# A hybrid attention layer on eight cores: who scales the selected heads, who makes the first low parts, and finer steps at the joins

## The chip, the cores and the metric

The kernel runs on all 8 cores of one Trainium2 chip, as one program with another block of 128 tokens on each core. A core has five engines that run their own instruction streams and meet at semaphores: TensorE (PE in the rows; its weight loads are PEld), VectorE (DVE), ScalarE (ACT), GpSimd (POOL) and SyncE (SP), which issues nearly all DMAs here. The time is that of the slowest core, in microseconds of the device. Two runs of the kernel before took 284.27 and 296.23 us, median 290.25. The execution that was profiled took 287.03 us; the slowest core spanned 285.1 us of it.

## The reference

One decoder layer over 1024 tokens of width 1024. `a = rms_norm(x)`, `proj = a @ w_in`, and 16 heads of width 64: eight heads of native sparse attention (three branches with the same queries: compressed blocks, selected blocks, a window of 512) and eight heads with a window of 128 and sinks. Every score has an ALiBi term. The branch that matters here is the selected one:

```python
    imp = jnp.einsum('bgrtn,nj->bgtj', p_cmp, overlap)
    ...
    _, sel_idx = lax.top_k(score, top_n)
    ...
    return g[..., 0:1] * o_cmp + g[..., 1:2] * o_slc + g[..., 2:3] * o_win
```

and then

```python
        mix = jnp.concatenate([o_nsa, o_swa], axis=-1) @ w_out[i]
        h = h + rms_norm(mix, norm_mix_post[i])
        m = rms_norm(h, norm_mlp_pre[i])
        u = jnp.square(jax.nn.relu(m @ w_up[i]))
        h = h + rms_norm(u @ w_down[i], norm_mlp_post[i])
```

All data are float32.

## The kernel before

**Two parts.** A product that must be near float32 is made of three fast ones: each operand is split into a high part (`w_hi`, a copy to float32r by ScalarE, L1031) and a low part (`w_lo`, operand minus high part, by VectorE in `convert`, L1255, or by GpSimd, L1588), and TensorE adds high*high, low*high and high*low (`three`, L701 to L703). A weight "pair" is 128x1024 numbers, 512 KB: it lands in a `raw` slot, gets its high and low part in one of 8 ring places, and is used by TensorE. A raw slot is free for the next load when the low part of its pair is made; SyncE waits for that (`load`, L640). From the MLP's loads on there are 12 raw slots.

**Stages.** Norm and the first projections; then the attention, which is split in blocks: `swa` (sinks), `cmp` (compressed), `win` (window) and `sel` (selected), each for two head groups of 4 heads, so sel 0 and sel 1 come last. For each head: scores (TensorE, L903 and L904), mask and maximum (`take`, VectorE, L1396), exponential (`exp`, ScalarE, L1138), 1/sum (`post`, VectorE, L1411), scaling by that and the gate (`scale`: GpSimd, L1558; for sel 1 `scale_last`: VectorE, L1458). Then, for each tile of 128 keys ("step"): `turn` (four transposes, L927), `hi` (ScalarE copies PSUM to `pt_hi`), `lo` (VectorE, `pt_lo`, L1466) and `weigh` (the product with the values, L943 and L944). sel 0 and sel 1 have 8 steps each. `project` multiplies the mixed heads by `w_out`: chunks 0 to 7 in three parts (L701), chunks 8 to 15 in plain float32 (L955), 14 records of which end the stage.

**The order** of all this on the engines is made by a planner in the program (`plan`, L445): a list schedule with estimated costs, the dependences (`needs`), a rule that GpSimd and some VectorE instructions exclude each other (`shared`), and a table `later` with a number for each kind of work that shifts its turn. What it gives is fixed when the program is built.

**Join to the MLP.** y, the product, lies in two PSUM banks. ScalarE squares and sums each half (`junk`, L1186), takes the root (L1192), VectorE the reciprocal (L1490) and the diagonal matrix `diag` with it (L1501). TensorE then makes m transposed from x and y: 8 products with the identity, 8 with `diag` (L979), in two halves of 512 columns. ScalarE makes `m_hi` of each half, VectorE `m_lo` (L1504), and the first MLP product U0 may start with the first half. VectorE then makes y normed (L1507), GpSimd adds x to it (`h`, L1598), and three low parts, a sum of squares and a root follow before U0's result can be used. GpSimd also makes `xg` and `gg`, two products with the gains (L1581, L1583), before the join.

**MLP.** 8 steps of `U` (up, 4 pairs) and 8 of `D` (down, 4 pairs), in the order U0 U1 U2 D0 U3 D1 ... U7 D5 D6 D7. After U: relu (ScalarE), square (GpSimd, L1605), `turn_u` (4 transposes, L991), `u_hi`, `u_lo` (L1515), which D reads. ScalarE and VectorE make the parts of the pairs two steps ahead, in program order with the parts of u. For the last square, u 7, the transposes stand behind the second of D6's four pairs, and `u_hi`, `u_lo` behind all weights of D7.

**End.** Root of the sum of squares, y times it plus h in two halves (L1539), each stored by a DMA (L692).

## Time and profile before

| | |
|---|---|
| two runs | 284.27 and 296.23 us, median 290.25 |
| profiled execution | 287.03 us, span of its slowest core 285.1 us |
| spans of the cores | 278.1 to 285.1 us |
| TensorE busy | 262.8 us, 92% |
| VectorE busy | 214.9 us, 75% |
| ScalarE busy | 187.7 us, 66% |
| GpSimd busy | 67.2 us, 24% |
| moved by DMA | 58.90 MB, mean 207 GB/s |

The busy time is a mean over stages with other limits. The span begins with some 45 us in which x and the first weights arrive; from there TensorE is nearly always busy, and what can be gained is where it stands idle, each time for a microsecond or less. Those idle times, and what is queued on VectorE before them, are what to read.

### The profile page before, as it was taken

What the parts mean: (1) busy time and instruction counts of PE and PEld (TensorE: products, weight loads), DVE (VectorE), ACT (ScalarE), POOL (GpSimd) and SP (SyncE); (2) the same over time, 40 slices, a digit from 0 to 9 for tenths busy, and PEclk for the clock granted to TensorE, in tenths of its full rate; (3) what the DMA queues carried; (4) which work ended last, traced back from release to release, by engine and by line L of the source; (5) the groups of instructions that cost most, each with busy time, mean ns of one, the idle gap of its engine ahead of it and who ended that gap; (6) DMA issues with size and microseconds to landing.
All of it is one profiled execution on the core that took longest, in us unless ns stands there. A gap on an engine that the chain in (4) does not pass through costs nothing.

```text
span 285.1 us, 4185 instructions; the slowest of 8 cores (278.1 to 285.1 us)
## 1 busy us (share of the span) xinstructions
PE 262.8 (92%) x1497; PEld 222.4 (78%) x1497; DVE 214.9 (75%) x344; ACT 187.7 (66%) x303; POOL 67.2 (24%) x54
## 2 busy tenths in 40 slices
PE   0899959999999999999989999899999999999992
PEld 0788736999997999997768786578788888888871
DVE  2699779993275768776896974486999999787843
ACT  4798381321294778565798975267998788686831
POOL 0000000000000041216995409961115012020200
PEclk9999995999999999999999999999999999999999
DMA  7999955080837620000169990646999999999801
GB/s 232 277 333 302 290 191 168 5 324 17 283 89 284 223 74 0 3 0 0 54 210 295 309 381 9 222 156 217 274 314 331 338 349 352 322 299 334 328 3 74
DMA packets 17444, 58.90 MB, mean 207 GB/s; under 512 B 2576, under 2 KB 3088, under 8 KB 17296
## 3 DMA queue, kind: packets, MB, share of 16 engines
q1 hardware_dynamic: 17280, 58.50, 61.9%
q10 hardware_dynamic: 144, 0.14, 0.3%
q8 instruction: 12, 0.20, 0.3%
q14 instruction: 8, 0.07, 0.1%
HBM read 58.11 MB, written 0.52 MB: 206 GB/s over the span
## 4 chain that ended last, share of the span: by engine, by line
PE 73%; DVE 12%; DMA 8%; ACT 3%; issue 2%; SPq 1%; DVEq 0%; ACTq 0%
PE psum L701 15%; PE psum L703 15%; PE psum L702 15%; PE psum L786 5%; DMA raw<-weights 5%; PE psum L927 4%; DVE w_lo L1255 4%; DMA raw<-xT 4%; PE psum L904 3%; PE psum L903 3%; PE psum L955 2%; PE psum L943 2%; PE psum L944 2%; DVE sq_sum L1287 2%; PE psum L714 2%
## 5 line engine op out<-in xcount | busy, mean ns | idle before, releaser
L1255 DVE TENSOR_TENSOR w_lo<-raw,w_hi 128x1024 fp32r<-128x1024 f32 (+1 forms) x74 | 91.3, 1276 | 13.9 <-ACT w_hi L1031 13.4
L1031 ACT ACTIVATE w_hi<-raw 128x1024 fp32r<-128x1024 f32 (+1 forms) x84 | 86.0, 1056 | 19.5 <-DMA raw<-weights 15.1
L701 PE MATMUL psum<-w_hi,x_parts 128*128 128x256 f32 (+1 forms) x136 | 40.8, 300 | 0.8 <-DVE w_lo L1255 0.8
L703 PE MATMUL psum<-w_lo,x_parts 128*128 128x256 f32 (+1 forms) x136 | 40.1, 295 | 0.0
L702 PE MATMUL psum<-w_hi,x_parts 128*128 128x256 f32 (+1 forms) x136 | 40.1, 295 | 0.0
L714 PE MATMUL psum<-x_parts,w_hi 128*128 128x512 f32 x64 | 24.0, 471 | 7.1 <-ACT w_hi L1031 6.7
L1605 POOL TENSOR_TENSOR u<-r 128x512 f32<-128x512 f32 x8 | 13.7, 1715 | 61.5 <-ACT r L1227 61.5
L701 PEld LDWEIGHTS psum<-w_hi,x_parts 128*128 128x128 f32 x136 | 25.9, 191 | 1.9 <-DVE w_lo L1255 1.0
L702 PEld LDWEIGHTS psum<-w_hi,x_parts 128*128 128x128 f32 x136 | 25.9, 191 | 0.9
L703 PEld LDWEIGHTS psum<-w_lo,x_parts 128*128 128x128 f32 x136 | 25.9, 190 | 0.6
L701 PE MATMUL psum<-w_hi,u_hi 128*128 128x512 f32 x64 | 25.7, 402 | 0.6 <-DVE u_lo L1515 0.5
L701 PE MATMUL psum<-w_hi,m_hi 128*128 128x512 f32 x64 | 25.1, 392 | 0.6 <-DVE m_lo L1504 0.6
L1588 POOL TENSOR_TENSOR w_lo<-raw,w_hi 128x1024 fp32r<-128x1024 f32 x10 | 24.0, 2440 | 6.4 <-ACT w_hi L1031 6.4
L703 PE MATMUL psum<-w_lo,u_hi 128*128 128x512 f32 x64 | 25.0, 391 | 0.0
L702 PE MATMUL psum<-w_hi,u_lo 128*128 128x512 f32 x64 | 25.0, 390 | 0.0
L703 PE MATMUL psum<-w_lo,m_hi 128*128 128x512 f32 x64 | 25.0, 390 | 0.0
L702 PE MATMUL psum<-w_hi,m_lo 128*128 128x512 f32 x64 | 24.9, 389 | 0.0
L714 PEld LDWEIGHTS psum<-x_parts,w_hi 128*128 128x128 f32 x64 | 13.8, 223 | 11.9 <-ACT w_hi L1031 6.7
L1466 DVE TENSOR_TENSOR pt_lo<-psum,pt_hi 128x512 fp32r<-128x512 f32 x30 | 19.7, 684 | 4.4 <-ACT pt_hi L1031 4.2
L1031 ACT ACTIVATE pt_hi<-psum 128x512 fp32r<-128x512 f32 x30 | 16.8, 598 | 5.5 <-PE psum L927 3.3
L1567 POOL TENSOR_SCALAR p_swa<-p_swa,rgate 128x256 f32<-128x256 f32 x8 | 3.7, 478 | 66.3 <-DVE rgate L1445 66.3
L701 PEld LDWEIGHTS psum<-w_hi,u_hi 128*128 128x128 f32 x64 | 12.0, 188 | 3.5 <-DVE u_lo L1515 1.2
(182 smaller groups left out, 536.6 us busy)
## 6 DMA issues: line engine op xcount, KB each, us to landing
raw<-weights SPq DMA_DIRECT2D x87, 512.0 KB, 9.6
raw<-xT SPq DMA_DIRECT2D x8, 512.0 KB, 12.8
raw<-w SPq DMA_DIRECT2D x8, 512.0 KB, 6.3
gain<-gains SPq DMA_DIRECT2D x1, 1024.0 KB, 7.6
t_d<-consts SPq DMA_DIRECT2D x1, 512.0 KB, 3.7
x_res<-x_own SPq DMA_DIRECT2D x1, 512.0 KB, 15.5
gain_out<-gains SPq DMA_DIRECT2D x1, 512.0 KB, 16.4
out<-y SPq DMA_DIRECT2D x2, 256.0 KB, 2.1
```

What stands on the lines that cost most here:

```text
L701: pe.matmul(dst, a_hi, hi, start=first, stop=False)
L702: pe.matmul(dst, a_lo, hi, start=False, stop=False)
L703: return pe.matmul(dst, a_hi, lo, start=False, stop=last)
L714: return pe.matmul(bank(n).rearrange("p (t q) -> p t q", q=P), w[PLACE[PAIR["Kc", k // 4]]][:].rearrange("p a c -> p (a c)")[:, at:at + P] ...
L786: last = pe.matmul(hidden_sums[kv][:, hh, :, late:late + CMP_PAD], raw[slot][:, at:at + P], zkv[:, 4 * (part % 2) + i, 2 * kv:2 * kv + 2, ...
L903: pe.matmul(dst, q, k_hi[:, tiles, g, :], start=True, stop=False)
L927: last = pe.transpose(bank(TURN_BANK[t])[:, j * P:(j + 1) * P], prob[kind, g][j][:, kt * P:(kt + 1) * P], ident[:])
L1031: copy = lambda dst, src, **kw: act.activation(dst, src, ACT.Copy, **kw)
L1255: TT(w_lo[PLACE[m]][:].rearrange("p a c -> p (a c)")[:, at:], raw[RAW_SLOT[RAW_NO["w", m]]][:, at:], f32(w_hi[PLACE[m]][:]).rearrange("p a ...
L1466: TT(pt_lo[PARTS[t]][:], bank(TURN_BANK[t]), f32(pt_hi[PARTS[t]][:]), ALU.subtract).then_inc(s_lo, 1)
L1588: pool.tensor_tensor(w_lo[PLACE[m]][:].rearrange("p a c -> p (a c)"), raw[RAW_SLOT[RAW_NO["w", m]]][:], w_hi[PLACE[m]][:].rearrange("p a c ...
L1605: pool.tensor_tensor(u[j % 2][:], r[j % 2][:], r[j % 2][:], ALU.mult).then_inc(s_u, 1)
```

## The change

- GpSimd scales all eight selected heads (before: VectorE scaled the four of sel 1), one at a time, and then makes `xg` and `gg`. It makes four low parts, those of the first four pairs of `w_out`.
- VectorE makes the low parts of the first six MLP pairs (before: GpSimd), between the `lo` of sel 0 and sel 1.
- The planner's table of shifts has other numbers, so the order changes in the earlier attention as well.
- The rows m of the MLP are turned and split in four quarters (banks 4 to 7) instead of two halves; y times gain is made as one half before `diag` and two quarters behind it.
- u 7 is turned behind the first pair of D6, and its parts stand ahead of the last pair of D7.
- The result is made and stored in three pieces (512, 256, 256 columns).

The planner's table in the diff stands for all of its numbers with its first line.

```diff
--- before.py
+++ after.py
@@ -58,7 +58,7 @@
 MLP = ["U0", "U1"] + [s for j in range(6) for s in (f"U{j + 2}", f"D{j}")] + ["D6", "D7"]
 N_PAIRS = PAIR_MLP + 4 * len(MLP)
 WHOLE = list(range(PAIR_O + 4, PAIR_MLP))
-BY_POOL = [*range(PAIR_O, PAIR_O + 4), *range(PAIR_MLP, PAIR_MLP + 6)]
+BY_POOL = [*range(PAIR_O, PAIR_O + 4)]
 
 RING = 8
 PLACE = [2, 3, 4, 5, 6, 7, 2, 4, 0, 1, 5, 2, 4, 3, 0, 1] + [0, 1, 2, 3, 4, 5, 4, 5] + [(m - 2) % RING for m in range(PAIR_MLP, N_PAIRS)]
@@ -323,6 +323,7 @@
             return psum[:, n * COLS:n * COLS + width]
 
         pt, ob = [bank(4), bank(5)], [bank(6), bank(7)]
+        m_bank = [bank(4 + q, 2 * P) for q in range(4)]
         sums = bank(SUMS_BANK)
 
 
...
@@ -425,7 +426,7 @@
         TURN_BEFORE, PARTS_BEFORE = before(TURN_BANK), before(PARTS)
 
         LAST = NB - 1
-        SCALES = [(b, None) for b in range(LAST - 1)] + [(LAST - 1, j) for j in range(HPG)]
+        SCALES = [(b, None) for b in range(LAST - 1)] + [(b, j) for b in (LAST - 1, LAST) for j in range(HPG)]
 
         def n_posts(b):
             return {"cmp": 11, "sel": HPG}.get(BLOCKS[b][0], 2)
@@ -436,7 +437,7 @@
 
         def turned_needs(b):
 
-            return SCALED_END[b] + (HPG - 1 if b == LAST - 1 else 0)
+            return SCALED_END[b] + (HPG - 1) * (b - LAST + 2 if b >= LAST - 1 else 0)
 
 
         N_EARLY, N_AHEAD = 6, RING + 1
@@ -450,17 +451,21 @@
                 "PE": {"weigh": range(len(STEPS)), "turn": range(len(STEPS)), "scores": range(len(ITEMS)),
                        "turn_keys": range(len(TURNED)), "piece": range(len(PIECES)), "project": range(len(PROJECT))},
                 "DVE": {"lo": range(len(STEPS)), "out_mix": CLOSES, "post": posts, "a_lo": range(len(TURNED)), "keys_lo": range(len(TURNED)),
-                        "scale_last": range(HPG), "take": range(len(ITEMS))},
+                        "take": range(len(ITEMS)),
+                        "w_lo": [m for m in EARLY if m not in BY_POOL]},
                 "ACT": {"hi": range(len(STEPS)), "out_copy": CLOSES, "out_hi": CLOSES[:2], "a_hi": range(len(TURNED)),
                         "keys_hi": range(len(TURNED)), "exp": range(len(ITEMS)), "w_hi": EARLY},
-                "POOL": {"scale": SCALES, "out_lo": CLOSES[:2], "w_lo": EARLY, "gain_product": range(2)},
+                "POOL": {"scale": SCALES, "out_lo": CLOSES[:2], "pool_lo": BY_POOL, "gain_product": range(2)},
                 "SP": {"load": [*EARLY[:FEW], "t_d", *EARLY[FEW:FEW + 4], "gain", *EARLY[FEW + 4:], "x"]},
             }
-            later = {"turn_keys": -286, "keys_hi": -59, "keys_lo": -24, "scores": -177, "weigh": -152, "hi": 26, "post": -143, "project": -136, "out_copy": 352,
...
+            later = {"turn_keys": -164, "keys_hi": -411, "keys_lo": -531, "scores": -212, "weigh": -104, "hi": -280, "post": -140, "project": -10, "out_copy": -579,
...
             engine_of = {w: e for e, ws in lists.items() for w in ws}
             end_of = lambda b: STEP_END[NO[b]] - 1
+
+            def low(m):
+                return "pool_lo" if m in BY_POOL else "w_lo", m
 
             def needs(what, n):
                 if what == "scores":
...
@@ -602,6 +605,7 @@
 
 
         N_OUTER = 4
+        STORED = [slice(0, COLS), slice(COLS, COLS + 256), slice(COLS + 256, D_MODEL)]
         BEGIN = {("x", 0): COLS, ("w", 0): FIRST_W}
         PREPARE = []
         for item in RAW[:RAW_NO["x", OWN] + 1]:
@@ -687,10 +691,10 @@
 
             sp.wait_ge(s_tr, STEP_END[NO["sel", 0]])
             sp.dma_start(gain_out[:], gains[:, 2, :]).then_inc(s_last_gain, 16)
-            for c in range(2):
-                sp.wait_ge(s_o, c + 1)
-                sp.dma_start(out[:, c * COLS:(c + 1) * COLS], y[:, c * COLS:(c + 1) * COLS]).then_inc(s_out, 16)
-            sp.wait_ge(s_out, 32)
+            for n, cols in enumerate(STORED):
+                sp.wait_ge(s_o, n + 1)
+                sp.dma_start(out[:, cols], y[:, cols]).then_inc(s_out, 16)
+            sp.wait_ge(s_out, 16 * len(STORED))
 
 
         @block.tensor
...
@@ -971,13 +973,13 @@
 
             pe.wait_ge(s_pre, 2)
             for part, (src, diagonal) in enumerate(((xg, ident), (yg, diag))):
-                for c in range(2):
+                for q in range(4):
                     if part:
-                        pe.wait_ge(s_yg, c + 1)
+                        pe.wait_ge(s_yg, max(2, q + 1))
                         pe.wait_ge(s_dg, 1)
-                    for j in range(4):
-                        last = pe.matmul(pt[c][:, j * P:(j + 1) * P], src[:, (4 * c + j) * P:(4 * c + j + 1) * P], diagonal[:],
-                                         start=(part == 0 and j == 0), stop=(part == 1 and j == 3))
+                    for j in range(2):
+                        last = pe.matmul(m_bank[q][:, j * P:(j + 1) * P], src[:, (2 * q + j) * P:(2 * q + j + 1) * P], diagonal[:],
+                                         start=(part == 0 and j == 0), stop=(part == 1 and j == 1))
                     if part:
                         last.then_inc(s_mt, 1)
 
@@ -985,8 +987,6 @@
                 pe.wait_ge(s_u, j + 1)
                 if j >= 2:
                     pe.wait_ge(s_ul, j - 1)
-                else:
-                    pe.wait_ge(s_ml, j + 1)
                 for f in range(4):
                     last = pe.transpose(pt[j % 2][:, f * P:(f + 1) * P], u[j % 2][:, f * P:(f + 1) * P], ident[:])
                 last.then_inc(s_ut, 1)
@@ -1000,8 +1000,8 @@
                     for k in range(KD):
                         if k % 2 == 0:
                             pe.wait_ge(*lo_ready(m0 + k // 2))
-                        if j == 0 and k % 4 == 0:
-                            pe.wait_ge(s_ml, k // 4 + 1)
+                        if j == 0 and k % 2 == 0:
+                            pe.wait_ge(s_ml, k // 2 + 1)
                         last = three(bank(2 + j % 2), m_hi[:, k, :], m_lo[:, k, :], m0 + k // 2, k % 2, k == 0, k == KD - 1)
                         if k in (1, 3, 5):
                             last.then_inc(s_used, 1)
@@ -1016,7 +1016,7 @@
                             for c in range(2):
                                 last = three(ob[c], u_hi[j % 2][:, f, :], u_lo[j % 2][:, f, :], m0 + f, c, j == 0 and f == 0, False)
                             last.then_inc(s_used, 1)
-                            if j == 6 and f == 1:
+                            if j == 6 and f == 0:
                                 turn_u(7)
                     else:
                         for c in range(2):
@@ -1195,9 +1195,9 @@
                 act.wait_ge(s_y, c + 1)
                 row_squares(c, bank(c))
             root(0)
-            for c in range(2):
-                act.wait_ge(s_mt, c + 1)
-                copy(m_hi[:, 4 * c:4 * c + 4, :].rearrange("p k q -> p (k q)"), pt[c]).then_inc(s_mh, 1)
+            for q in range(4):
+                act.wait_ge(s_mt, q + 1)
+                copy(m_hi[:, 2 * q:2 * q + 2, :].rearrange("p k q -> p (k q)"), m_bank[q]).then_inc(s_mh, 1)
             for m in range(PAIR_MLP + N_EARLY, PAIR_MLP + N_AHEAD):
                 convert(m)
             for c in range(2):
@@ -1217,7 +1217,7 @@
                 j = int(name[1:])
                 m = PAIR_MLP + 4 * n + RING
                 for p in range(4):
-                    if p == 2 and name == "D6":
+                    if p == 3 and name == "D5":
                         turned_u_hi(7)
                     if p == (0 if name == "U0" else 3) and name[0] == "U":
 
...
@@ -1476,8 +1470,8 @@
                 last.then_inc(s_om, 1)
 
             for what, n in ORDER["DVE"]:
-                {"take": score_item, "post": post, "scale_last": scale_last, "lo": turned_lo, "out_mix": mixed_add,
-                 "a_lo": a_lo, "keys_lo": selected_lo}[what](n)
+                {"take": score_item, "post": post, "lo": turned_lo, "out_mix": mixed_add,
+                 "a_lo": a_lo, "keys_lo": selected_lo, "w_lo": convert}[what](n)
 
 
             def first_half(n):
@@ -1492,17 +1486,18 @@
 
             half = [slice(0, COLS), slice(COLS, D_MODEL)]
             dve.wait_ge(s_pre, 2)
-            for c in range(2):
-                dve.wait_ge(s_ss, c + 1)
-                if c == 0:
-                    first_half(0)
-                TT(yg[:, half[c]], bank(c), gg[:, half[c]], ALU.mult).then_inc(s_yg, 1)
+            dve.wait_ge(s_ss, 1)
+            first_half(0)
+            TT(yg[:, half[0]], bank(0), gg[:, half[0]], ALU.mult).then_inc(s_yg, 2)
             row_rstd(0)
             TS(diag[:], ident[:], stat[:, 0:1], None, ALU.mult).then_inc(s_dg, 1)
-            for c in range(2):
-                dve.wait_ge(s_mh, c + 1)
-                TT(m_lo[:, 4 * c:4 * c + 4, :].rearrange("p k q -> p (k q)"), pt[c],
-                   f32(m_hi[:, 4 * c:4 * c + 4, :]).rearrange("p k q -> p (k q)"), ALU.subtract).then_inc(s_ml, 1)
+            for q in range(2):
+                TT(yg[:, COLS + 256 * q:COLS + 256 * (q + 1)], bank(1)[:, 256 * q:256 * (q + 1)], gg[:, COLS + 256 * q:COLS + 256 * (q + 1)],
+                   ALU.mult).then_inc(s_yg, 1)
+            for q in range(4):
+                dve.wait_ge(s_mh, q + 1)
+                TT(m_lo[:, 2 * q:2 * q + 2, :].rearrange("p k q -> p (k q)"), m_bank[q],
+                   f32(m_hi[:, 2 * q:2 * q + 2, :]).rearrange("p k q -> p (k q)"), ALU.subtract).then_inc(s_ml, 1)
             for c in range(2):
                 STT(y[:, half[c]], bank(c), stat[:, 0:1], gain[:, 0, half[c]], ALU.mult, ALU.mult).then_inc(s_yn, 1)
             for m in range(PAIR_MLP + N_EARLY, PAIR_MLP + N_AHEAD):
...
@@ -1535,8 +1530,8 @@
                 TT(y[:, half[c]], ob[c], gain_out[:, half[c]], ALU.mult).then_inc(s_yl, 1)
             row_rstd(2)
             dve.wait_ge(s_yl, 2)
-            for c in range(2):
-                STT(y[:, half[c]], y[:, half[c]], stat[:, 2:3], h[:, half[c]], ALU.mult, ALU.add).then_inc(s_o, 1)
+            for cols in STORED:
+                STT(y[:, cols], y[:, cols], stat[:, 2:3], h[:, cols], ALU.mult, ALU.add).then_inc(s_o, 1)
 
 
         @block.gpsimd
...
```

On GpSimd, around the selected heads. Before (`p_sel_161` to `_164` are the heads of sel 0, `w_lo_113`, `_114`, `_107` to `_110` the ring places of the first six MLP pairs, and the row ahead is the last pair of `w_out`):

```order
L1588 TENSOR_TENSOR w_lo_110<-raw_83,w_hi_102 128x1024
L1558 TENSOR_SCALAR p_sel_161<-p_sel_161,rgate,gate 128x1024
...
L1558 TENSOR_SCALAR p_sel_164<-p_sel_164,rgate,gate 128x1024
L1588 TENSOR_TENSOR w_lo_113<-raw_84,w_hi_105 128x1024
L1581 TENSOR_TENSOR xg<-x_res,gain 128x1024
L1583 TENSOR_TENSOR gg<-gain 128x1024
L1588 TENSOR_TENSOR w_lo_114<-raw_85,w_hi_106 128x1024
...
L1588 TENSOR_TENSOR w_lo_110<-raw_86,w_hi_102 128x1024
L1598 TENSOR_TENSOR h<-y,x_res 128x512 x2
```

And of the change (`p_sel_165` to `_168` are the heads of sel 1):

```order
L1583 TENSOR_TENSOR w_lo_110<-raw_83,w_hi_102 128x1024
L1569 TENSOR_TENSOR qa<-mixed,qa 128x2x128
L1553 TENSOR_SCALAR p_sel_161<-p_sel_161,rgate,gate 128x1024
...
L1553 TENSOR_SCALAR p_sel_168<-p_sel_168,rgate,gate 128x1024
L1576 TENSOR_TENSOR xg<-x_res,gain 128x1024
L1578 TENSOR_TENSOR gg<-gain 128x1024
L1593 TENSOR_TENSOR h<-y,x_res 128x512 x2
```

The four heads of sel 1 came in, six low parts went out, and the low part of the second sink group (`qa`) stands behind the pairs of `w_out` instead of ahead of the last window scaling.

On VectorE, over the sixteen steps of sel 0 and sel 1. Before (`pt_lo` is the `lo` of a step):

```order
L1466 TENSOR_TENSOR pt_lo_191<-psum,pt_hi_184 128x512
L1458 TENSOR_SCALAR p_sel_166<-p_sel_166,rgate,gate 128x1024
L1466 TENSOR_TENSOR pt_lo_188<-psum,pt_hi_181 128x512
L1458 TENSOR_SCALAR p_sel_167<-p_sel_167,rgate,gate 128x1024
L1466 TENSOR_TENSOR pt_lo_189<-psum,pt_hi_182 128x512
L1466 TENSOR_TENSOR pt_lo_190<-psum,pt_hi_183 128x512
L1466 TENSOR_TENSOR pt_lo_191<-psum,pt_hi_184 128x512
L1458 TENSOR_SCALAR p_sel_168<-p_sel_168,rgate,gate 128x1024
L1475 TENSOR_TENSOR mixed_sel<-psum,mixed 64x256 x2
```

Of the change, the last of these steps up to the join:

```order
L1460 TENSOR_TENSOR pt_lo_189<-psum,pt_hi_182 128x512
L1255 TENSOR_TENSOR w_lo_108<-raw_82,w_hi_100 128x1024
L1460 TENSOR_TENSOR pt_lo_190<-psum,pt_hi_183 128x512
L1460 TENSOR_TENSOR pt_lo_191<-psum,pt_hi_184 128x512
L1255 TENSOR_TENSOR w_lo_109<-raw_83,w_hi_101 128x1024
L1469 TENSOR_TENSOR mixed_sel<-psum,mixed 64x256 x2
L1255 TENSOR_TENSOR w_lo_110<-raw_86,w_hi_102 128x1024
L1480 TENSOR_SCALAR stat<-ss 128x1
```

The scalings left VectorE; the fourth low part stands ahead of the last two `lo`, the fifth ahead of the mixing of sel 1, the sixth behind it. The first three stand behind the `lo` of step 4 of sel 0 and of steps 0 and 1 of sel 1.

At the join, also on VectorE. Before:

```order
L1486 TENSOR_SCALAR stat<-ss 128x1
L1499 TENSOR_TENSOR yg<-psum,gg 128x512 x2
L1490 RECIPROCAL stat<-std 128x1
L1501 TENSOR_SCALAR diag<-ident,stat 128x128
L1504 TENSOR_TENSOR m_lo<-psum,m_hi 128x512 x2
L1507 SCALAR_TENSOR_TENSOR y<-psum,stat,gain 128x512 x2
```

And of the change:

```order
L1480 TENSOR_SCALAR stat<-ss 128x1
L1491 TENSOR_TENSOR yg<-psum,gg 128x512
L1484 RECIPROCAL stat<-std 128x1
L1493 TENSOR_SCALAR diag<-ident,stat 128x128
L1495 TENSOR_TENSOR yg<-psum,gg 128x256 x2
L1499 TENSOR_TENSOR m_lo<-psum,m_hi 128x256 x4
L1502 SCALAR_TENSOR_TENSOR y<-psum,stat,gain 128x512 x2
```

The second half of `yg` moved behind `diag`, and `m_lo` is four instructions.

## Rows read from the trace of the kernel before

**Rows 1.** Page, part 1: busy us (share of the span) xinstructions of each engine.

```profile
PE 262.8 (92%) x1497; PEld 222.4 (78%) x1497; DVE 214.9 (75%) x344; ACT 187.7 (66%) x303; POOL 67.2 (24%) x54
```

**Rows 2.** The cores: span and mean granted TensorE clock.

```profile
core 5: 278.1 us, clock 0.997
...
core 7: 285.1 us, clock 0.987
```

**Rows 3.** Waits of PE, core 7: us in total, times, longest.

```profile
PE psum L943 <- DVE pt_lo L1466: 1.0, 2, 0.7
...
PE psum L701 <- DVE u_lo L1515: 0.5, 1, 0.5
```

**Rows 4.** Timeline, DVE, end of the window heads: start, length, engine, line, operation.

```profile
127.31 1.88 DVE L1447 TENSOR_TENSOR rgate<-rgate,gate 128x4 f32<-128x4 f32 x1
```

**Rows 5.** Timeline, POOL, DVE and PE, between sel 0 and sel 1.

```profile
159.46 0.81 DVE L1458 TENSOR_SCALAR p_sel<-p_sel,rgate,gate 128x1024 f32<-128x1024 f32 x1
159.62 2.90 POOL L1588 TENSOR_TENSOR w_lo<-raw,w_hi 128x1024 fp32r<-128x1024 f32 x1 [6.07 <-ACT w_hi L1031]
161.00 2.07 DVE L1458 TENSOR_SCALAR p_sel<-p_sel,rgate,gate 128x1024 f32<-128x1024 f32 x1
163.72 0.50 PE L943 MATMUL psum<-pt_hi,v 128*128 128x512 f32 x1 [0.67 <-DVE pt_lo L1466]
```

**Rows 6.** Lines by form: count, then busy us, mean ns of one.

```profile
L1255 DVE TENSOR_TENSOR w_lo<-raw,w_hi 128x1024 fp32r<-128x1024 f32 x73 | 90.4, 1281 | 13.9 <-ACT w_hi L1031 13.4
...
L1588 POOL TENSOR_TENSOR w_lo<-raw,w_hi 128x1024 fp32r<-128x1024 f32 x10 | 24.0, 2440 | 6.4 <-ACT w_hi L1031 6.4
...
L1558 POOL TENSOR_SCALAR p_sel<-p_sel,rgate,gate 128x1024 f32<-128x1024 f32 x4 | 5.3, 1373 | 0.0
```

**Rows 7.** Stretches: length, busy us (instructions) of each engine, clock, DMA share, GB/s.

```profile
160.00:175.00 15.00, 14.33 (x80) 11.68 (x79) 11.37 (x17) 12.86 (x21) 7.07 (x3) 1.00 0.73 269
```

**Rows 8.** Timeline, POOL: the first gain product.

```profile
170.44 2.39 POOL L1581 TENSOR_TENSOR xg<-x_res,gain 128x1024 f32<-128x1024 f32 x1 [7.93 <-DMA x_res<-x_own]
```

**Rows 9.** Timeline, all engines, the join to the MLP.

```profile
175.16 11.57 POOL L1588 TENSOR_TENSOR w_lo<-raw,w_hi 128x1024 fp32r<-128x1024 f32 x5
...
182.27 0.29 ACT L1192 ACTIVATE std<-ss,stat 128x1 f32<-128x1 f32 x1
183.06 1.44 DVE L1501 TENSOR_SCALAR diag<-ident,stat 128x128 f32<-128x128 f32 x1
184.65 2.02 PE L979 MATMUL psum<-diag,yg 128*128 128x128 f32 x16 [1.35 <-DVE diag L1501]
185.82 0.60 ACT L1031 ACTIVATE m_hi<-psum 128x512 fp32r<-128x512 f32 x1 [3.25 <-PE psum L979]
186.45 0.69 DVE L1504 TENSOR_TENSOR m_lo<-psum,m_hi 128x512 fp32r<-128x512 f32 x1 [1.94 <-ACT m_hi L1031]
187.28 0.47 PE L701 MATMUL psum<-w_hi,m_hi 128*128 128x512 f32 x1 [0.61 <-DVE m_lo L1504]
187.95 1.40 DVE L1507 SCALAR_TENSOR_TENSOR y<-psum,stat,gain 128x512 f32<-128x512 f32 x2
```

**Rows 10.** Timeline of core 4, DVE, the same instruction there.

```profile
179.31 0.40 DVE L1501 TENSOR_SCALAR diag<-ident,stat 128x128 f32<-128x128 f32 x1
```

**Rows 11.** Timeline, DVE and PE, the start of D7.

```profile
273.12 0.68 DVE L1515 TENSOR_TENSOR u_lo<-psum,u_hi 128x512 fp32r<-128x512 f32 x1
...
273.86 0.50 PE L701 MATMUL psum<-w_hi,u_hi 128*128 128x512 f32 x1
```

**Rows 12.** Waits of PE on core 1.

```profile
PE psum L701 <- DVE u_lo L1515: 2.1, 2, 1.3
```

**Rows 13.** Timeline, ACT: the last weight pair's high part.

```profile
270.89 1.06 ACT L1031 ACTIVATE w_hi<-raw 128x1024 fp32r<-128x1024 f32 x1 [0.19 <-DMA raw<-weights]
```

**Rows 14.** Page, part 2: mean busy share of the 16 DMA engines, 40 slices.

```profile
DMA  7999955080837620000169990646999999999801
```

**Rows 15.** Page, part 6: DMA issues, count, KB each, median us from issue to landing.

```profile
out<-y SPq DMA_DIRECT2D x2, 256.0 KB, 2.1
```

More of the change, by code:

```diff
@@ L526, in needs @@
                         return [("take", len(ITEMS) - 1), ("out_mix", CLOSES[PROJECT[n][1] // 2])]
-                    return [("take", len(ITEMS) - 1), ("out_lo", CLOSES[PROJECT[n][1] // 2]), ("w_lo", PAIR_O + n // 2)]
+                    return [("take", len(ITEMS) - 1), ("out_lo", CLOSES[PROJECT[n][1] // 2]), low(PAIR_O + n // 2)]
                 if what == "w_hi":
@@ L1523, in _ @@
                         turned_u_lo(j - 1)
-                    if p == 2 and name == "D6":
+                    if p == 3 and name == "D5":
                         turned_u_lo(7)
```

27 lines of the change are left out of this document (9 added, 18 removed).

## The prediction

> **What bounds the kernel now.** I read the page's busy times first: TensorE works 262.8 us of the span, 92% [rows 1]. Most of the rest is the start, where x and the first weights arrive and which the change leaves alone. So from about 45 us on the kernel is bound by TensorE, and the change takes no work from it: it has the same products and transposes. What can be won is idle time of TensorE, and I list it from its waits and the timeline. There are few such places: 1.0 us in two waits for the `lo` of a step [rows 3], one of them 0.67 us long [rows 5], so the other is about 0.35 us; 1.35 us for `diag` and 0.61 us for the first half of m [rows 9]; 0.5 us for the low part of the first u [rows 3]; and a short one at the start of D7 [rows 11]. Against these stands what the change puts on VectorE. The cores are the last view: they end between 278.1 and 285.1 us [rows 2], and since the slowest is the time, I work with core 7 and its own places.
>
> **The change, part by part.**
>
> *Scalings of sel 1 to GpSimd.* VectorE loses four instructions, 0.81 us where nothing disturbs them, but one of them took 2.07 us: it started at 161.00 while GpSimd was inside a low part (159.62 to 162.52), and ended right behind that. The `lo` behind it was late and TensorE idled 0.67 us [rows 5]. In the change GpSimd has no low part there. It scales the eight heads at 1.31 us each (5.25 us busy for four) [rows 6]. By the rows before, sel 0 could be scaled from about 147 us, the last pair of `w_out` being ready a little earlier in the new order, with waits for the sums of heads 1 to 3; so sel 0 is done near 154, sel 1 near 159. Sel 1's transposes are issued near 160.5 by the new order. That is 1.5 us of cover; without it each 1.31 us scaling would be seen in full. Term: -0.7.
>
> *The six low parts on VectorE.* On GpSimd one took 2.44 us, on VectorE 1.28 us in the mean [rows 6] and some 1.2 us alone. VectorE was busy 11.37 of the 15 us from 160 to 175 [rows 7]. It gets 6 x 1.2 = 7.2 us and loses 4 x 0.8 = 3.2 us, less the 1.3 us that one scaling lost in waiting. Only five of the six stand ahead of the mixing of sel 1, so the stretch (three of the four scalings lie in it) comes to about 11.4 + 6.0 - 2.4 - 1.3 = 13.7 of 15 us. It fits, if nothing blocks. Each `lo` takes 0.6 us for 0.9 us of TensorE's work, and there are three-part projections of 0.68 us between the steps, so a low part of 1.2 us is absorbed over two or three steps; the first four stand behind the `lo` that are due next. Bounds: 0 if all are absorbed, and 5 x 1.2 = 6.0 us if each is seen in full. I take 0, by rows 7. What they trigger: their raw slots come free some 10 us earlier, and SyncE issues five loads near 165 to 178 us that before came at 177 to 187, behind the load of x's own rows in the queue and at a time with DMA engines idle. They cost nothing.
>
> *One lock.* The row at 161.00 shows that such VectorE work and a GpSimd instruction on the same data memory run one after the other. The fourth low part, by my count due at about 170.8, can meet `xg`, which started at 170.44 when x landed and took 2.39 us [rows 8]. I put this at 0 in the sum, since on most cores x lands a little later relative to the attention, and keep it as a rival. The Trainium skill (SBUF — State Buffer, Who interferes with whom) has this as an exclusive lock: of a VectorE instruction with two inputs in this memory and a GpSimd instruction that reads it, the one that issues second is blocked until the first has finished. By that rule, which speaks against this part of the change, the sum would be the first rival's.
>
> *Earlier order.* At 127.31 an instruction on 4 columns took 1.88 us, behind GpSimd's mask [rows 4], and the following `lo` was late: the 0.35 us wait. In the new order more pieces of the key projection stand between the last window scores and that `weigh`. Bounds: -0.5 and, as it moves every wait of this part, +0.5. I take -0.3.
>
> *`diag`.* ScalarE's root ended at 182.56; `diag` began at 183.06 and took 1.44 us [rows 9], against 0.40 us on core 4 [rows 10]. On core 7 it fell inside GpSimd's five low parts, 175.16 to 186.73 [rows 9]. In the change GpSimd has nothing there, and `yg`'s second half no longer stands ahead of the reciprocal. So `diag` is ready near 183.2, and TensorE's part starts right behind its products with the identity, which end at 183.3. Bounds: 184.65 - 183.2 = 1.45 and, if `diag` still takes 0.4 us, 1.2. Term: -1.3.
>
> *Quarters.* A half reached ScalarE 1.17 us after TensorE's part began (184.65 to 185.82), its high part took 0.60, its low part 0.69 [rows 9]. A quarter is ready 0.5 us sooner, and for its parts I take 0.4 and 0.42 us (half the columns would be 0.30 and 0.35, no saving 0.60 and 0.69). Then U0 can start 1.7 us after the part began, and TensorE itself is busy until 1.9: the wait of 0.61 us goes. But what is late next is the chain through y: y was begun 3.30 us after the part began (187.95), now at about 2.9, behind the fourth quarter. From y on the chain is VectorE's and unchanged, up to the low part of the first u, for which TensorE already waits 0.5 us [rows 3]. So the gain at D0 is y's 0.4 us, not 0.6, and the wait there grows by 0.2. If the quarters save nothing in length it is nearly 0. Term: -0.4.
>
> *u 7.* On core 7 its low part was made at 273.12 to 273.80 and D7 began at 273.86 [rows 11], so it waited for it, some 0.2 us by TensorE's pace; on core 1 the same place holds up to 1.3 us [rows 12]. Now it is turned one pair sooner, 6 products of 0.23 us, and its parts pass the last pair of D7, which is needed three pairs later. Term: -0.2.
>
> *Stores.* The last one is half as large but there are three of them to issue one after the other, and one took 2.1 us to land [rows 15]. Bounds -0.3 and +0.3; I take 0.
>
> Sum: -0.7 - 0.3 - 1.3 - 0.4 - 0.2 = -2.9 us. The profiled execution took 287.0 us, which makes **284.1 us**, 1.0% less. That execution stands 3.2 us below the median of the runs shown (290.25) and 2.8 us above the faster of them.
>
> **The rivals.**
>
> *The lock is met.* `xg` is under way when the fourth low part is due; it waits to 172.83, ends near 174, and the last two `lo` behind it come 1.2 us late, with TensorE waiting. Against it: it needs x to land in a gap of about 2 us. For it: on core 7, the slowest, it did. 284.1 + 1.2 = 285.3 us.
>
> *Weights become the bound.* The MLP starts 2.7 us sooner, but the DMA engines are full over most of the MLP [rows 14], and on core 7 the last pair's high part already waited for its load (270.89) [rows 13]; it was needed behind three groups of three products after D7's start, 273.86 + 3 x 0.7, at about 275.9. If the loads do not move with it, the gain ahead of the MLP is given back: 287.0 us less 0.2 is 286.8. Against it: the loads are released by low parts, which move too, and five of them leave ahead of time.
>
> *VectorE becomes the bound* (slower). In the selected steps the low parts stand ahead of `lo`, VectorE has 13.7 us of work in 15 by my own count, and with the two gain products in its way (2 x 2.39) it has more than fits. All five seen in full, 6.0 us, and one such block, 2.4 us, give 284.1 + 8.4 = 292.5 us; it decides from 2.9 us of new waits on, at which the gain is gone. Against it: the 3.6 us of free time in rows 7.
>
> *A shorter start.* Core 7 ends 7 us behind core 5 [rows 2], mostly from the start. An execution without that lateness has a slowest core some 3 us earlier: 281.1 us. The faster of the two runs shown speaks for it, and nothing in the change.
>
> *It moves no wait*, because the places named are covered by others: 287.0 us; I see nothing for it, as TensorE's waits name exactly what is moved.
>
> **How the numbers follow.** Forecast 0.41, lock 0.18, weights 0.09, VectorE 0.08, shorter start 0.22, nothing moved 0.02. The range takes the forecast, the lock, the shorter start with its term bounds (281.1 - 1.3 = 279.8) and the weights with 1.5 us of the unfavourable bounds (288.3): **279.8 to 288.3**. Over 2% (5.7 us, below 281.3) is about what a measurement of this kernel can tell from no change. Faster by that: most of the shorter start, and a little of the forecast, 0.25. Slower by that (above 292.8): the upper half of the VectorE case, 0.05. Within 2%: 0.70.
>
> **What would show it.** In TensorE's waits: the 0.67 us wait gone and no new one for `lo` of sel 1's last two steps (if there is one, of 1 us or more, the lock was met); `diag` near 0.2 to 0.4 us on every core and no wait ahead of its part above 0.2 us; U0 without a wait and the wait before D0 at 0.6 to 0.8 us; no wait at D7. GpSimd's scalings done by 160 us. New waits of TensorE for `lo` in sum above 2.9 us, or for low parts of D6 and D7 late in the MLP, would make the forecast wrong.

## The result

Eleven runs of the changed kernel took 280.83 us in the median (279.62 to 298.66), ten of the kernel before 289.96 us (284.04 to 299.1). Each kernel has some executions, 294.9 us and more, in which a die runs at a lower clock; without them the ratio is 0.9865, with a 95% interval of 0.984 to 0.989: 1.35% faster, some 3.8 us. By the 2% rule that is no change; the forecast was 1.0%. The profiled execution took 280.28 us, with a span of 278.4 us on its slowest core, core 1. From the page after, part 1 (answers rows 1), and from the view of the cores (rows 2):

```profile
PE 259.5 (93%) x1497; PEld 220.5 (79%) x1497; DVE 218.8 (79%) x350; ACT 187.4 (67%) x305; POOL 58.9 (21%) x52
```

```profile
core 0: 277.1 us, clock 0.994
core 1: 278.4 us, clock 0.997
...
core 4: 275.4 us, clock 0.997
```

The slowest and the fastest core now lie 3.0 us apart (7.0 in rows 2). TensorE's waits on core 1, us in total, times, longest:

```profile
PE psum L705 <- issue: 1.4, 1, 1.4
PE psum L945 <- DVE pt_lo L1460: 1.2, 1, 1.2
PE psum L705 <- DVE u_lo L1510: 0.9, 1, 0.9
```

The waits for `diag` and for the first part of m are gone. The one for the first u grew from 0.5 (rows 3) to 0.9. And there is a wait for a `lo` of 1.2 us that is not one of the two of rows 3.

To compare kernels without the luck of the start, I read the start of fixed instructions from each core's timeline and take differences, in one profiled execution of each kernel. C is the last record of the compress product, S of the last scores, W of the last weighing, P of the last plain projection, D the first with `diag`, then U0, y (on VectorE), D0, D7, M the last matmul record, E the end. In each cell the lowest and highest core, and the median in brackets:

| | before | changed | forecast |
|---|---|---|---|
| start to C | 85.6 to 91.9 (87.5) | 85.7 to 87.2 (86.8) | none |
| C to S | 56.30 (56.30) | 55.71 (55.71) | -0.3 |
| S to W | 26.93 (26.93) | 26.00 to 27.82 (26.10) | -0.7 |
| W to P | 5.82 (5.82) | 5.80 to 5.86 (5.81) | 0 |
| P to D | 2.69 to 4.65 (3.97) | 2.31 (2.31) | -1.3 |
| D to y | 3.29 to 4.62 (3.30) | 2.82 (2.82) | -0.4 |
| y to D0 | 17.39 to 17.68 (17.40) | 17.39 (17.39) | 0 |
| D0 to D7 | 68.33 to 70.23 (68.63) | 68.31 to 68.35 (68.32) | -0.2 |
| D7 to M | 5.21 to 5.39 (5.35) | 5.21 (5.21) | 0 |
| M to E | 5.83 to 5.98 (5.85) | 5.90 to 6.39 (6.15) | 0 |
| C to E | 192.3 to 196.2 (193.7) | 189.7 to 191.4 (189.9) | -2.9 |

Behind C the median core won 3.8 us and the worst core 4.8 us. Core 7, on which the forecast was made, went from 193.15 to 189.98, which is 3.2 us. In this execution of the changed kernel few cores met a wait that other executions have on more of them (below), so the median here is a lucky one.

The join, from TensorE's timeline on core 1 after (rows 9 before):

```profile
176.66 1.95 PE L981 MATMUL psum<-ident,xg 128*128 128x128 f32 x16
178.54 2.02 PE L981 MATMUL psum<-diag,yg 128*128 128x128 f32 x16
180.32 0.48 PE L705 MATMUL psum<-w_hi,m_hi 128*128 128x512 f32 x1
```

and VectorE's there:

```profile
178.10 0.29 DVE L1493 TENSOR_SCALAR diag<-ident,stat 128x128 f32<-128x128 f32 x1
178.31 0.75 DVE L1495 TENSOR_TENSOR yg<-psum,gg 128x256 f32<-128x256 f32 x2
179.67 1.77 DVE L1499 TENSOR_TENSOR m_lo<-psum,m_hi 128x256 fp32r<-128x256 f32 x4 [0.62 <-ACT m_hi L1031]
```

`diag` took 0.29 us (1.44 in rows 9; 0.285 to 0.289 on all eight cores) and no row of TensorE has idle time ahead of it. A quarter of `m_lo` takes 0.44 us (1.77 for four; I took 0.42).

The new wait, from the timelines of core 1 after, GpSimd, VectorE and TensorE:

```profile
165.31 2.40 POOL L1576 TENSOR_TENSOR xg<-x_res,gain 128x1024 f32<-128x1024 f32 x1 [12.03 <-DMA x_res<-x_own]
165.71 3.07 DVE L1255 TENSOR_TENSOR w_lo<-raw,w_hi 128x1024 fp32r<-128x1024 f32 x1
168.71 1.27 DVE L1460 TENSOR_TENSOR pt_lo<-psum,pt_hi 128x512 fp32r<-128x512 f32 x2
169.44 0.50 PE L945 MATMUL psum<-pt_hi,v 128*128 128x512 f32 x1 [1.17 <-DVE pt_lo L1460]
```

and of core 2 of the same execution:

```profile
165.33 1.21 DVE L1255 TENSOR_TENSOR w_lo<-raw,w_hi 128x1024 fp32r<-128x1024 f32 x1
165.95 2.83 POOL L1576 TENSOR_TENSOR xg<-x_res,gain 128x1024 f32<-128x1024 f32 x1 [13.04 <-DMA x_res<-x_own]
166.46 1.28 DVE L1460 TENSOR_TENSOR pt_lo<-psum,pt_hi 128x512 fp32r<-128x512 f32 x2
```

and of core 0:

```profile
161.77 2.41 POOL L1576 TENSOR_TENSOR xg<-x_res,gain 128x1024 f32<-128x1024 f32 x1 [9.89 <-DMA x_res<-x_own]
164.12 2.41 POOL L1578 TENSOR_TENSOR gg<-gain 128x1024 f32<-128x1024 f32 x1
164.28 3.33 DVE L1255 TENSOR_TENSOR w_lo<-raw,w_hi 128x1024 fp32r<-128x1024 f32 x1
```

This is the rival of the lock, met on some cores and not on others. On core 1 x's rows landed 0.4 us before the fourth low part was due: it took 3.07 us instead of 1.21, and the last two `lo` stood behind it. On core 2 VectorE was first, and it was GpSimd's product that became longer, 2.83 us, which cost nothing. On core 0 x had landed 2.5 us before, and the low part waited for the second product, `gg`, which stands right behind the first: so the low part can be held up when x lands anywhere in the 4.8 us before it is due, and not only in the 2.4 us of `xg`. From S to W core 1 took 27.58 us, core 0 27.82, core 6 26.83; the five others 26.0 to 26.2. By the Trainium skill's rule in the prediction (SBUF — State Buffer, Who interferes with whom) the one that issues second is blocked until the other has finished: cores 1 and 2 agree with it, in the two directions.

How often the lock is met can be read from four more executions, of variants below that leave everything up to W as it is in the changed kernel (m in halves, two stores, u 7 as before, first square sooner). From S to W their medians over the cores are 27.33, 27.13, 27.02 and 26.52 us, where this one has 26.10. Over the 40 cores of the five executions it is 26.0 to 27.9 us, 26.89 in the mean, and 24 of them lose 0.6 us or more against 26.00. The kernel before has 26.93 on all eight.

### The profile page after: what moved, and what is told of

Read it like the earlier page. It is cut to its first block, busy times and chain, and to the rows that moved or that the text cites. A ratio compares the mean times of both kernels' runs of the same rounds, so it can differ in the third digit from the quotient of the medians.

```text
span 278.4 us, 4194 instructions; the slowest of 8 cores (275.4 to 278.4 us)
## 1 busy us (share of the span) xinstructions
PE 259.5 (93%) x1497; PEld 220.5 (79%) x1497; DVE 218.8 (79%) x350; ACT 187.4 (67%) x305; POOL 58.9 (21%) x52
## 4 chain that ended last, share of the span: by engine, by line
PE 71%; DVE 13%; DMA 9%; ACT 3%; issue 3%; SPq 1%; DVEq 0%; ACTq 0%
PE psum L705 14%; PE psum L707 14%; PE psum L706 14%; DVE w_lo L1255 7%; PE psum L790 5%; DMA raw<-xT 4%; DMA raw<-weights 4%; PE psum L929 4%; PE psum L907 3%; PE psum L908 3%; PE psum L957 2%; PE psum L945 2%; PE psum L946 2%; PE psum L710 2%; DVE sq_sum L1287 1%
## 5 line engine op out<-in xcount | busy, mean ns | idle before, releaser
L1255 DVE TENSOR_TENSOR w_lo<-raw,w_hi 128x1024 fp32r<-128x1024 f32 (+1 forms) x80 | 101.8, 1308 | 11.3 <-ACT w_hi L1031 10.6
L718 PE MATMUL psum<-x_parts,w_hi 128*128 128x512 f32 x64 | 22.2, 440 | 8.8 <-ACT w_hi L1031 8.3
L718 PEld LDWEIGHTS psum<-x_parts,w_hi 128*128 128x128 f32 x64 | 12.6, 205 | 12.6 <-ACT w_hi L1031 8.3
L1269 DVE SCALAR_TENSOR_TENSOR x_parts<-raw,first_w,x_parts 128x1024 fp32r<-128x1024 f32 (+1 forms) x9 | 10.4, 1161 | 6.8 <-ACT x_parts L1031 6.7
```

Source lines behind the costliest of these rows:

```text
L718: return pe.matmul(bank(n).rearrange("p (t q) -> p t q", q=P), w[PLACE[PAIR["Kc", k // 4]]][:].rearrange("p a c -> p (a c)")[:, at:at + P] ...
L1255: TT(w_lo[PLACE[m]][:].rearrange("p a c -> p (a c)")[:, at:], raw[RAW_SLOT[RAW_NO["w", m]]][:, at:], f32(w_hi[PLACE[m]][:]).rearrange("p a ...
L1269: return STT(x[:, own, 1, i, :], tiles(raw[RAW_SLOT[RAW_NO["x", i]]][:, first:end]), gain_k[:, i:i + 1], f32(x[:, own, 0, i, :]), ALU.mult ...
```

## The experiments

Each of these experiments is one profiled execution (the last has more runs); its stages are given as in the table, median over the eight cores (lowest to highest), and compared with the changed kernel unless said otherwise. Their times (279.3 to 283.5 us, one run each, and a second of 294.8 for the kernel before with one `lo` moved) carry the luck of the start and decide nothing.

**m in halves.** The changed kernel, with the join's two parts, `m_hi`, `m_lo` and `yg`'s second half as halves:

```diff
-                for q in range(4):
+                for c in range(2):
...
-            for q in range(4):
-                dve.wait_ge(s_mh, q + 1)
-                TT(m_lo[:, 2 * q:2 * q + 2, :].rearrange("p k q -> p (k q)"), m_bank[q],
+            for c in range(2):
+                dve.wait_ge(s_mh, c + 1)
+                TT(m_lo[:, 4 * c:4 * c + 4, :].rearrange("p k q -> p (k q)"), pt[c],
```

> The changed kernel with m turned and split in two halves of 512 columns again (the second half of y times gain stays behind the diagonal matrix). From the start of TensorE's part with diag to U0's first product: 1.78 us in the changed kernel, 2.63 before. Theory of the prediction (the quarters shorten the join, but the chain through y decides): U0 comes back to about 2.6, a wait of 0.6 us, y from 2.82 to 3.2 to 3.3 us behind that start, and D0 later by only 0.4 to 0.5 us against the changed kernel. Rival (U0's start decides the MLP): D0 and the end move by the full 0.85 us. Rival (the gain at the join is only that of diag): nothing moves.

Measured: D to U0 2.63 us on all cores (1.78), U0 to y 0.66 (1.04), so y 3.30 us behind D (2.82), y to D0 17.40, P to D 2.31. U0 comes 0.85 us later, D0 only 0.47. The chain through y decides, and the 0.38 us more that U0 won are waited off at D0.

**Low parts back on GpSimd.**

```diff
+        ORDER["DVE"] = [x for x in ORDER["DVE"] if x[0] != "w_lo"]
+        first = ORDER["POOL"].index(("gain_product", 0))
+        ORDER["POOL"][first:] = [("pool_lo", PAIR_MLP), ("gain_product", 0), ("gain_product", 1)] + [("pool_lo", m) for m in BY_POOL[5:]]
```

> The changed kernel with the low parts of the first six MLP pairs back on GpSimd, behind the eight scalings (one ahead of the two gain products, five behind), all other work in the changed order. Theory (GpSimd's low parts held diag up): from the last plain projection record to the diag part, 2.31 us on all cores in the changed kernel, comes back to 2.7 to 4.7 us, with another number on each core, and diag to 0.4 to 2.4 us; no wait of TensorE for a lo of sel 1 (0 to 1.6 us in the changed kernel). Rival (the order around the reciprocal was what gained at the join): diag stays at 0.29 us and the stretch near 2.3 us. Rival (VectorE's load matters): the selected steps get shorter on all cores, below 26.0 us from the last score to the last weighing.

Measured: P to D 3.37 us (2.51 to 3.87), another number on each core; S to W 26.00 on all eight; y to D0 18.0 us on five cores (17.39); C to E 191.1 (189.9). On its slowest core, core 7, GpSimd's and VectorE's timelines:

```profile
173.66 11.66 POOL L1586 TENSOR_TENSOR w_lo<-raw,w_hi 128x1024 fp32r<-128x1024 f32 x5
...
179.74 0.96 DVE L1496 TENSOR_SCALAR diag<-ident,stat 128x128 f32<-128x128 f32 x1
```

So the five low parts are what stood in `diag`'s way, and the order around the reciprocal is the small part of it: P to D less the length of `diag` is 2.29 us on every core before, and 2.02 to 2.03 here as in the change, so it gives 0.27 us. The rest is `diag` itself, 0.48 to 1.85 us here (0.40 to 2.36 before, 0.29 in the change). On the five cores the low parts also hold back `h`, GpSimd's next work (on core 7 it starts at 185.28, right behind them), which is the 0.6 us at D0. And S to W is 26.00 with and without low parts on VectorE (core 7 of the changed kernel: 26.01): apart from the lock their 7.2 us cost TensorE nothing, as the sum had it. With the scalings on GpSimd, and its low parts there too, S to W is 0.93 us shorter than before: the move of the scalings is worth that, the rest of the new order included.

**Sel 1 scaled by VectorE.**

```diff
+        ORDER["POOL"] = [x for x in ORDER["POOL"] if x[0] != "scale" or x[1][0] != LAST]
+        for j, behind in enumerate([("post", (LAST, 1)), ("post", (LAST, 3)), ("lo", 18), ("lo", 19)]):
+            ORDER["DVE"].insert(ORDER["DVE"].index(behind) + 1, ("scale_last", j))
```

> The changed kernel with the four heads of sel 1 scaled by VectorE again, between its lo (behind the second and fourth reciprocal and behind the lo of steps 2 and 3 of sel 0), with the low parts of the MLP still on VectorE. Theory (VectorE has no room for both): 4 x 0.8 us more on VectorE between 150 and 165 us, scalings held up behind GpSimd's of sel 0 (1.2 us each), and from the last score to the last weighing 0.7 to 2.5 us more than the 26.0 to 27.8 of the changed kernel. Rival (only the lock with GpSimd's low part made the wait of 0.67 us before): 26.0 us as in the changed kernel, since GpSimd has no low part there.

The text says behind which instructions; the second scaling stands behind the fourth reciprocal. Measured: S to W 27.99 us (27.25 to 28.70), at least 1.25 more than 26.00 on every core, with the lock on top on some; C to E 192.3. From VectorE's timeline of its slowest core, core 7:

```profile
151.82 0.79 DVE L1468 TENSOR_SCALAR p_sel<-p_sel,rgate,gate 128x1024 f32<-128x1024 f32 x1
152.53 1.28 DVE L1476 TENSOR_TENSOR pt_lo<-psum,pt_hi 128x512 fp32r<-128x512 f32 x2
153.73 0.80 DVE L1468 TENSOR_SCALAR p_sel<-p_sel,rgate,gate 128x1024 f32<-128x1024 f32 x1
...
155.05 0.80 DVE L1468 TENSOR_SCALAR p_sel<-p_sel,rgate,gate 128x1024 f32<-128x1024 f32 x1
```

Three of the four scalings are at their undisturbed 0.8 us here, as GpSimd has no low part at that time (the first took 1.33 us, next to a scaling of GpSimd), and still they cost: right behind the last two, TensorE's transposes of sel 1 wait for a `lo`, 0.62 to 0.65 and 0.22 to 0.24 us on every core. So with the six low parts VectorE has no room for the scalings. (In the new order sel 1's first transposes come sooner than before, which also makes late scalings dearer; this run doesn't separate the two. Nor does it show what the scaling that was blocked for 2.07 us in the kernel before cost there by itself: no run has the scalings on VectorE with neither kind of low part near them.)

**The fourth low part behind the last `lo`.**

```diff
+        move("DVE", ("w_lo", PAIR_MLP + 3), ("w_lo", PAIR_MLP + 4))
```

> The changed kernel with the fourth low part on VectorE moved behind the last lo of sel 1 (one instruction moved, nothing else). Theory (the fourth part waits for GpSimd's gain product where x lands just before it, and the last two lo wait behind it): no wait of TensorE for a lo on any core, 26.0 us from the last score to the last weighing on all eight cores (26.0 to 27.8 in the changed kernel), the slowest core 1.0 to 1.8 us shorter behind the compress product (191.4 in the changed kernel, 190.0 then). Rival (late exponentials or loads made the wait): it stays on some cores. The mixing of sel 1 may come 0.2 to 0.4 us later without a wait.

Measured: S to W 26.00 on all eight cores, so the wait was this lock. But W to P became 5.80 to 9.80 us (5.81), and C to E 190.7 (189.5 to 193.7), worse than what it mends. From core 6, VectorE's and GpSimd's timelines:

```profile
167.92 4.82 DVE L1261 TENSOR_TENSOR w_lo<-raw,w_hi 128x1024 fp32r<-128x1024 f32 x2
172.77 0.87 DVE L1475 TENSOR_TENSOR mixed_sel<-psum,mixed 64x256 f32<-64x256 f32 x2
...
165.99 2.38 POOL L1582 TENSOR_TENSOR xg<-x_res,gain 128x1024 f32<-128x1024 f32 x1 [12.77 <-DMA x_res<-x_own]
168.33 3.32 POOL L1584 TENSOR_TENSOR gg<-gain 128x1024 f32<-128x1024 f32 x1
```

The two engines take turns: low part, `gg`, low part, and the mixing of sel 1, on which the last projections wait, stands behind all of it. My 0.2 to 0.4 us for that counted one blocked instruction; two low parts in a row wait twice.

**Two stores.** `STORED` with two halves:

> The changed kernel with the result made and stored in two halves again. From the last matmul record to the end: 5.85 us (5.83 to 5.98 over the cores) before, 6.15 (5.90 to 6.39) in the changed kernel. Theory (the third piece costs more in issue and in the multiply-add than the smaller last store saves): back to 5.85, 0.3 us less than the changed kernel, other stages as there. Rival (the end varies with the memory, not with the pieces): 5.9 to 6.4, spread over the cores as in the changed kernel.

Measured: M to E 5.86 us (5.83 to 6.08) against 6.15 (5.90 to 6.39). The other stages are as in the changed kernel but for S to W, which is 27.13 us as five cores lost 0.9 us or more by the lock. The third piece costs 0.3 us.

**The kernel before, one `lo` moved.**

```diff
+        move("DVE", ("lo", 3), ("post", (4, 0)))
```

> The kernel BEFORE with one instruction of VectorE moved: the lo of the last sink step ahead of the four small instructions of the window heads, one of which waited 1.9 us behind GpSimd's mask. From the compress product to the last score: 56.30 us before, 55.71 in the changed kernel, on every core. Theory (that blocked instruction is the whole of the 0.59 us that the changed order wins): 55.7 to 55.8 us with the old order otherwise. Rival (the new order of scores and key pieces wins it): stays at 56.3, or becomes longer because the window heads' scaling starts 0.7 us later.

Measured: C to S 55.66 us on all cores (55.66 to 55.67), against 56.30 before and 55.71 in the change, with S to W at 26.9 as before. On core 1 the blocked instruction (1.88 us in rows 4) is still there, with the `lo` now ahead of it:

```profile
122.95 0.68 DVE L1472 TENSOR_TENSOR pt_lo<-psum,pt_hi 128x512 fp32r<-128x512 f32 x1
123.56 0.17 DVE L1449 RECIPROCAL rgate<-den 128x4 f32<-128x4 f32 x1
123.76 1.28 DVE L1453 TENSOR_TENSOR rgate<-rgate,gate 128x4 f32<-128x4 f32 x1
```

One instruction moved gives all that the new table of shifts gives in this stage.

**The first square's parts sooner.**

```diff
-                    if name[0] == "U" and j and p == 3:
+                    if name[0] == "U" and j and p == (1 if j == 1 else 3):
                         turned_u_lo(j - 1)
```

and `turned_u_hi(0)` on ScalarE at the same place.

> The changed kernel with the parts of the first square, u 0, two pairs sooner on ScalarE and VectorE (behind the first of U1's converts instead of the third). From y to D0: 17.39 us in the changed kernel, with a wait of TensorE of 1.07 us for that low part. Theory (the wait is the place of the low part in VectorE's queue and nothing else): the wait goes, y to D0 16.3 to 16.5 us, and all that follows comes 0.9 to 1.1 us sooner, D0 to D7 stays at 68.3. Rival (weights or VectorE bound the MLP): D0 sooner but D0 to D7 grows by as much, the end where it was.

Measured: y to D0 16.72 us on all cores (17.39), 0.67 us less, where the theory had 0.9 to 1.1. No core waits for the low part of u 0 any more (the changed kernel waits 0.9 us in its rows); what is late next is the square itself, on GpSimd, for which the transposes of u 0 wait 0.25 to 0.29 us on all eight cores:

```profile
PE psum L991 <- POOL u L1602: 0.3, 1, 0.3
```

D0 to D7 is 68.31 in the median, but 70.10 on one core, where TensorE waits 1.5 us for a `u_lo` at D6.

**Fourth and fifth low part behind the mixing.**

> The changed kernel with the fourth and the fifth low part moved behind the mixing of sel 1, ahead of the sixth. Moving only the fourth behind the last lo took the wait from the weighings to the projections, where the mixing stood behind two low parts that alternated with GpSimd's two products. Theory (what waits behind a blocked low part is what counts): 26.0 us from the last score to the last weighing and 5.8 from there to the last projection record on all eight cores (26.0 to 27.8 and 5.8 in the changed kernel). The three low parts take 3.6 us from about 172 to 175.7 us and the join's first instruction is due at 176: the join stays at 2.31 us, or grows by up to 0.5 where GpSimd's product still runs. Rival (there is no room left ahead of the join): 1 us or more there.

Its edit is two moves, of `PAIR_MLP + 3` and `PAIR_MLP + 4`, ahead of `PAIR_MLP + 5`. Measured: S to W 26.00, W to P 5.80 and P to D 2.31 on all eight cores; C to E 190.05 (189.5 to 190.5), where the changed kernel has up to 191.4. From VectorE's timeline of its slowest core:

```profile
170.63 0.87 DVE L1476 TENSOR_TENSOR mixed_sel<-psum,mixed 64x256 f32<-64x256 f32 x2 [2.32 <-ACT mixed L1038]
171.53 3.50 DVE L1262 TENSOR_TENSOR w_lo<-raw,w_hi 128x1024 fp32r<-128x1024 f32 x3
174.95 0.15 DVE L1487 TENSOR_SCALAR stat<-ss 128x1 f32<-128x1 f32 x1
```

There was just room: the three end where the join begins. Against the one execution in the table the median does not move, as most of its cores had not met the lock; the worst core does. Against the 26.89 us that the five executions with the lock have in the mean, S to W is 0.9 us shorter.

**u 7 as before.** Turned behind D6's second pair, its parts behind all of D7's weights:

> The changed kernel with the last square, u 7, turned behind D6's second pair again and its parts behind all weights of D7. From D0 to D7: 68.33 to 70.23 us over the cores before (median 68.6), 68.31 to 68.35 in the changed kernel, and 68.32 or less in most cores of its variants so far. Theory (the parts of u 7 wait behind the last pair's load): 68.5 to 70 us again, on most cores above 68.4, with a wait of TensorE for that low part at D7. Rival (the freed raw slots and earlier loads keep D7 fed, the place of u 7 does nothing): 68.3 us on nearly all cores.

Measured: D0 to D7 68.42 us (68.31 to 69.21), D7 to M 5.35 (5.21), together 0.24 us more in the median. TensorE waits for u 7's low part at D7 on two of the eight cores, 0.23 and 0.74 us; in the kernel before on four, 0.27 to 1.27 us. The theory has its sign, but not its size, and it is not shown: with the new place single cores wait there too (0.80 us on core 7 with sel 1 on VectorE), D0 to D7 reaches 69.3 us in two other variants, and the last experiment, which has the new place, comes to the same 68.41 and 5.35 us in the median. What the kernel before lost there (up to 70.23) is therefore not the place of u 7 alone. That late loads are the rest, and that the sooner loads of the change keep them in time, was not tried apart.

**Three edits together.** The two moves, two stores, the first square sooner:

> The changed kernel with three edits together: fourth and fifth low part behind the mixing of sel 1, result made and stored in two halves, parts of the first square two pairs sooner. Taken from the single runs: 1.1 us (median over the cores of the changed kernel against 26.0, up to 1.9 on the slowest) for the first, 0.3 us for the second, 0.67 us for the third: 188.9 to 189.3 us behind the compress product on most cores where the changed kernel has 189.7 to 191.4. Theory (each edit takes away a wait that ends last): 278.8 to 279.8 us in fast executions, 1.6 to 2.0% under the kernel before, where the changed kernel is 1.35% under it. Rival (the loads bound the end of the MLP, which the third edit reaches sooner): D0 to D7 above 68.4 us on several cores, and 280 us or more.

Measured: 278.83 us in the median (277.66 to 280.18, 6 runs), ratio to the kernel before 0.9802 (0.9763 to 0.9842), so 2.0% faster than it, with an interval that leaves open whether it is over 2%, and about 0.6% faster than the change (0.9802 against 0.9865; the intervals just touch). C to E is 189.0 us, but on core 0, the slowest, 191.4, of which D0 to D7 is 70.66. Its page, part 2:

```profile
PE   0989999999999999999989999999999999999791
...
DMA  6999983565476420000599992547999999999602
```

and TensorE's wait there:

```profile
PE psum L712 <- DVE u_lo L1519: 1.9, 2, 1.5
```

The rival may hold in part: single cores lose at the end of the MLP what they won ahead of it, here 1.5 us at D6 and 0.4 at D7 in waits for parts of u that stand behind weights, with the DMA engines full. But the kernel before had 70.23 on one core too, and that the sooner start of D0 is what brings it here is not shown.

## Why the prediction was right, and where a step was off

The direction, the time's range and the size class came out: 1.35% measured where 1.0% was forecast. One step failed, the lock, and the profiled time met the range by another case than the forecast. Step by step:

- **Scaling of sel 1 on GpSimd**, -0.7: 26.93 to 26.00 where nothing else interferes, -0.93 (S to W with the low parts back on GpSimd and the scalings left there). That VectorE has no room for them now is shown by putting them back (+1.25 us or more); that the blocked scaling was the whole of the loss before is argued from rows 5. The prediction's 1.31 us for a scaling on GpSimd is 1.37 in the mean of rows 6, and it took 1.2; neither changes the term.
- **Low parts on VectorE**, 0: right (26.00 with and without them), apart from the lock.
- **One lock**, put at 0 and kept as a rival with 0.18: this step failed. It was met with loss on three of eight cores, the slowest among them, and cost 0.8 to 1.8 us there where I had 1.2; over the five executions it is 24 of 40 cores, up to 1.9 us, and 0.89 us in the mean of all 40 (26.89 against 26.00). That takes back nearly all of the 0.93 us of the scalings. I had argued that x mostly lands later and must land in a gap of about 2 us; but `gg` follows `xg` at once, so the gap is 4.8 us. The term should have been about +0.9 in the mean of the cores, and more for the slowest.
- **Earlier order**, -0.3: -0.59, and one `lo` is all of it. I read the wait as the idle time shown, 0.35 us; by the start of instructions TensorE lost 0.6.
- **`diag`**, -1.3: -1.42 on core 7 and -1.66 in the median, as the kernel before lost between 0.4 and 2.3 us by how far GpSimd was in a low part; 0.27 us of it, on every core, is the order around the reciprocal.
- **Quarters**, -0.4 at D0 and not 0.6: -0.47, with U0 0.85 us sooner. Right, the reason too.
- **u 7**, -0.2: -0.19 up to D7 on core 7, and -0.13 behind it. Undoing it costs 0.24 in the median, but another variant with the new place has the same stages, so that the place of u 7 is the cause is not shown.
- **Stores**, 0: +0.3 in the median, at the upper end of its bounds, and +0.54 on core 7, beyond them. The step that took the smaller last store and the third issue as even was off.

The stages of core 7 make 3.2 us instead of 2.9, but core 7 did not meet the lock in this execution, which is luck: in three of the four others it lost 1.0 to 1.9 us. The profiled time fell by 6.7 us, from 287.0 to 280.3, because core 7's late start (C at 91.90) was not there again (87.08 on core 1): what the case of a shorter start said, not the forecast's 284.1. The ratio of runs shows 3.8 us. That the slowest core often was one with a late `diag` and D7, and so won more than core 7, would fit (from C the worst of eight fell from 196.2 to 191.4), but one profile of each kernel doesn't show it.

The two rivals that cost most did not come: VectorE's queue was no bound, and the loads kept up, though the last run shows that they are near.

## What to carry to other kernels

Where two engines exclude each other, the price is not the blocked instruction but what stands behind it in its queue: put work that may be blocked behind what the critical engine waits for, not between, and count two in a row as waiting twice. A time that is the slowest of eight cores has to be worked out with each wait at its unlucky end. And one profiled execution is a sample of such waits: the changed kernel's met the lock with loss on three cores, another with the same order on seven. And a gain at one join is worth only what the next chain leaves of it: follow it to the next wait before adding it up.

## What the runs showed that I had not expected

- VectorE and GpSimd took strict turns when both had such work: two low parts and two gain products that take 2.4 and 4.8 us alone left the mixing of sel 1 until 172.77, 6.8 us behind the first product's start.
- An instruction of 4 columns took 1.88 us behind GpSimd's work (rows 4), as long as the low part of 1024 columns was held up on core 1 (3.07 us instead of 1.21), and moving a 0.68 us instruction ahead of it gave 0.6 us on all eight cores.
- GpSimd's scaling of 128x1024 took 1.2 us where no VectorE work of that kind was near (7.11 us for six), not the 1.37 of rows 6.
- A third store of 128 KB made the end 0.3 us longer and more uneven (5.90 to 6.39 us over the cores, 5.83 to 5.98 with two).
